# Two projections of a gated convolution as one Strassen product in natural layout

### Which function is being tuned?

```python
h = rms_norm(x, attn_norm)
proj = h @ w_in
h_c = proj[..., 0:512]
b_g = proj[..., 512:1024]
c_g = proj[..., 1024:1536]
...
u = c_g * h_c
y = lax.conv_general_dilated(u, conv_w[:, None, :], window_strides=(1,),
    padding=[(CONV_K - 1, 0)], dimension_numbers=("NWC", "WIO", "NWC"),
    feature_group_count=CONV_WIDTH)
return (b_g * y) @ w_out
```

### Which lines change?

The four halves of the weights of `hc` and `cg` become the quarters of one 1024 x 1024 matrix, and [hc, cg] = h times that matrix is computed by seven products of four matmuls of 512 columns, tokens on the partitions. GpSimd makes four sums of weights, `pair_sum`, ahead of those of the gates; the sums of activations are those that the gates use already. The products 3 and 5 are added onto the bank of product 0, and product 4 onto that of product 2. ScalarE copies four products into rows, VectorE adds the three others to them (`pair_add`) and multiplies the rows. TensorE then turns the result by eight transposes of 128 x 128 behind the blocks of `bg`, and ScalarE copies it to `hc` in the layout of before. The order of the loads changes with it.

```diff
--- before.py
+++ after.py
@@ -192,7 +192,13 @@
                 p.add((name, l, j), "act")
         for j in (0, 2, 1, 3, 4, 5):
             p.add(("z", l, j), "act")
-        for name, by in (("hc", "act"), ("bg", "act"), ("cg", "dve"), ("latT", "dve")):
+        for k in Y_ORDER:
+            by = "dve" if k in (0, 3, 5) else "act"
+            if k in (3, 5, 4):
+                p.place(("g", l, k), by, p.jobs[("g", l, {3: 0, 5: 0, 4: 2}[k])][1])
+            else:
+                p.add(("g", l, k), by)
+        for name, by in (("bg", "act"), ("uT", "act"), ("latT", "dve")):
             for j in range(2):
                 p.add((name, l, j), by)
         for j in range(6):
@@ -277,9 +283,11 @@
 
     units = []
     for l in range(DEPTH):
-        for name in ("vs", "lat", "qs", "ks", "hc", "bg", "cg"):
+        for name in ("vs", "lat", "qs", "ks"):
             units += [(name, l, h) for h in range(2)]
-        units += [("gs", l, 0), ("gx", l, 0), ("gb", l, 0), ("gq", l, 0)]
+        units += [("gs", l, 0), ("gx", l, 0)]
+        units += [("hc", l, 0), ("cg", l, 0), ("cg", l, 1), ("hc", l, 1), ("bg", l, 0), ("bg", l, 1)]
+        units += [("gb", l, 0), ("gq", l, 0)]
         for b in BRANCHES:
             units += [("gate", l, 4 * b + h) for h in (0, 2, 1, 3)]
             units += [("wy", l, 2 * b + h) for h in range(2)]
@@ -298,7 +306,9 @@
 
 
 def unit_end(name, l, i):
-    if name in ("qs", "ks", "vs", "lat", "hc", "bg", "cg"):
+    if name in ("hc", "cg"):
+        return ("g", l, {"hc": (5, 6), "cg": (3, 4)}[name][i])
+    if name in ("qs", "ks", "vs", "lat", "bg"):
         return (name, l, 1)
     if name == "gate":
         return ("p", l, i // 4, (5, 6, 3, 4)[i % 4])
@@ -546,6 +556,8 @@
         y_act_sums = sem("y_act_sums")
         y_weight_sums = sem("y_weight_sums")
         y_used = sem("y_used")
+        pair_weight_sums = sem("pair_weight_sums")
+        pair_ready = sem("pair_ready")
         added = sem("added")
         rt_a = sem("rt_a")
         rt_b = sem("rt_b")
@@ -692,6 +704,8 @@
         def y_quarters(src):
 
             return [src[:, 2 * k:2 * k + 2, t * P:(t + 1) * P] for t in range(2) for k in range(2)]
+
+        pair_rows = [area[:, a0:a0 + 512] for a0 in (mark + 2 * CB * T, mark, mark + 2 * CB * T + 512, mark + 512)]
 
         def work_rows(l):
 
@@ -915,6 +929,26 @@
                     pool.wait_ge(weight_sums, n)
 
                 wait_slot(pool, "gx", l)
+
+                def pair_sum(n, dst, x, y):
+
+                    for c in range(HC):
+                        cols = slice(512 * c, 512 * (c + 1))
+                        last = nc.gpsimd.tensor_tensor(dst[:, cols], x[:, cols], y[:, cols], ALU.subtract)
+                    last.then_inc(pair_weight_sums, 1)
+                    pool.wait_ge(pair_weight_sums, 4 * l + n)
+
+                b11, b21, b12, b22 = (unit(name, l, h) for name in ("hc", "cg") for h in range(2))
+                wait_unit(pool, "hc", l, 0)
+                wait_unit(pool, "cg", l, 0)
+                pair_sum(1, b12, b12, b11)
+                wait_unit(pool, "cg", l, 1)
+                pair_sum(2, t2_unit(l), b22, b12)
+                wait_pe(pool, "g", l, 0)
+                pair_sum(3, b11, t2_unit(l), b11)
+                wait_pe(pool, "g", l, 1)
+                pair_sum(4, b21, t2_unit(l), b21)
+                wait_pe(pool, "g", l, 3)
                 for b in BRANCHES:
                     n = 4 * branch_at[(l, b)]
                     b11, b21, b12, b22 = (gate_unit(l, b, i) for i in range(4))
@@ -1042,6 +1076,27 @@
                 if k == WO_BLOCKS - 1:
                     mm.then_inc(pe_done, 1)
 
+            def pair_product(l, k):
+
+                ps = begin("g", l, k)
+                if k == 2:
+                    pe.wait_ge(act_sums, 4 * (l + 1))
+                at = sums(l)
+                left = (hT[:, 0:HC, 0:P], hT[:, HC:DC, 0:P], at[:, 0], at[:, 1], at[:, 3], at[:, 2], hT[:, HC:DC, P:T])[k]
+                if k in (0, 1):
+                    wait_unit(pe, "hc", l, k)
+                elif k == 4:
+                    wait_unit(pe, "cg", l, 1)
+                else:
+                    pe.wait_ge(pair_weight_sums, 4 * l + {2: 1, 3: 2, 5: 3, 6: 4}[k])
+                right = (unit("hc", l, 0), unit("hc", l, 1), unit("cg", l, 0), t2_unit(l), unit("cg", l, 1), unit("hc", l, 0), unit("hc", l, 1))[k]
+                right = right.rearrange("p (c n) -> p c n", c=HC)
+                onto = k in (3, 4, 5)
+                for c in range(HC):
+                    mm = pe.matmul(ps[:, :], left[:, c, :], right[:, c, :], start=c == 0 and not onto, stop=c == HC - 1,
+                                   skip_group_check=True)
+                mm.then_inc(pe_done, 1)
+
             def gate_product(l, b, k):
 
                 ps = begin("p", l, b, k)
@@ -1242,9 +1297,16 @@
                                            qsT[r0:r0 + SBD, h // 2, q0:T], start=True, stop=True)
                             if i == per - 1:
                                 mm.then_inc(pe_done, 1)
-                for name in ("hc", "bg", "cg"):
-                    for j in range(2):
-                        blocks(name, l, name, 0, (name, l, j), j)
+                for k in Y_ORDER:
+                    pair_product(l, k)
+                for j in range(2):
+                    blocks("bg", l, "bg", 0, ("bg", l, j), j)
+                for t in range(TT):
+                    pe.wait_ge(pair_ready, TT * l + t + 1)
+                    ps = begin("uT", l, t)
+                    for c in range(CB):
+                        mm = pe.transpose(ps[:, c * P:(c + 1) * P], pair_rows[2 * t][:, c * P:(c + 1) * P], ident[:])
+                    mm.then_inc(pe_done, 1)
 
                 pe.wait_ge(lat_ready, l + 1)
                 for j in range(2):
@@ -1654,13 +1716,25 @@
                         for i, (c0, c1) in enumerate(((0, QR), (QR, QR + KVR))) for t in range(TT)],
                     [(0, 2, QR), (2, 4, KVR)], lat_ss)
 
+                def pair_copy(k, row, scale=1.0):
+
+                    wait_pe(act, "g", l, k)
+                    done(act.activation(pair_rows[row], B("g", l, k)[:, :], ACT.Copy, scale=scale), "g", l, k)
+
+                pair_copy(1, 0)
                 act.wait_ge(z_abs, l + 1)
                 act.activation(l0[:, :, :], l0[:, :, :], ACT.Exp)
                 link(act.activation(l1[:, :, :], l1[:, :, :], ACT.Exp))
+                pair_copy(2, 2)
                 act.activation(l0[:, :, :], l0[:, :, :], ACT.Ln, bias=1.0)
                 act.activation(l1[:, :, :], l1[:, :, :], ACT.Ln, bias=1.0).then_inc(z_sp, 1)
-                copy_pair("hc", l, hc)
+                pair_copy(4, 1)
+                pair_copy(6, 3, -1.0)
                 copy_pair("bg", l, bg)
+                act.wait_ge(pair_ready, TT * l + TT)
+                for t in range(TT):
+                    wait_pe(act, "uT", l, t)
+                    done(act.activation(hc[:, :, t * P:(t + 1) * P], B("uT", l, t)[:, :], ACT.Copy), "uT", l, t)
 
                 wait_read(act, "cum", l, 5)
                 act.activation(l0[:, :, :], z0[:, :, :], ACT.Exp).then_inc(a_ready, 1)
@@ -2057,9 +2131,21 @@
                     last = dve.tensor_scalar(lat[:, t, QR:QR + KVR], lat[:, t, QR:QR + KVR], nst[:, 5, 2 + t:3 + t], None, ALU.mult)
                 last.then_inc(lat_ready, 1)
 
+                def pair_add(k, row):
+
+                    return dve.tensor_tensor(pair_rows[row], pair_rows[row], B("g", l, k)[:, :], ALU.add)
+
+                wait_pe(dve, "g", l, 0)
+                wait_read(dve, "g", l, 1)
+                done(pair_add(0, 0), "g", l, 0)
                 dve.wait_ge(z_sp, l + 1)
                 dve.scalar_tensor_tensor(out=l0[:, :, :], in0=z0[:, :, :], scalar=0.0, in1=l0[:, :, :], op0=ALU.max, op1=ALU.add)
                 link(dve.scalar_tensor_tensor(out=l1[:, :, :], in0=z1[:, :, :], scalar=0.0, in1=l1[:, :, :], op0=ALU.max, op1=ALU.add))
+                wait_pe(dve, "g", l, 3)
+                wait_read(dve, "g", l, 4)
+                done(pair_add(3, 1), "g", l, 3)
+                so_far()
+                dve.tensor_tensor(pair_rows[0], pair_rows[0], pair_rows[1], ALU.mult).then_inc(pair_ready, 1)
                 keep = before[:, :].unsqueeze(1).to_broadcast([P, H, P])
                 dve.scalar_tensor_tensor(out=l0[:, :, 0:P], in0=l0[:, :, 0:P], scalar=-1.0, in1=keep, op0=ALU.mult, op1=ALU.mult)
                 dve.tensor_scalar(l0[:, :, P:T], l0[:, :, P:T], -1.0, None, ALU.mult)
@@ -2068,18 +2154,18 @@
                 dve.tensor_tensor(z0[:, :, 0:P], z0[:, :, 0:P], hide, ALU.add)
                 link(dve.tensor_tensor(z1[:, :, :], z1[:, :, :], hide, ALU.add))
 
-                for j in range(2):
-                    wait_read(dve, "hc", l, j)
-                    wait_pe(dve, "cg", l, j)
-                    m = hc[:, 2 * j:2 * j + 2, :]
```

(10 more changed lines are left out.)

### Where does the old version spend its time?

How to read it: one execution, slowest core, us unless ns; L and a number is a source line. 1 busy time by engine, 2 the same in 40 slices (tenths; PEclk the granted TensorE clock), 3 DMA queues, 4 the chain that set the end, 5 groups by cost and what they waited for, 6 DMA issues and landing times.

```text
span 991.2 us, 14070 instructions
## 1 busy us (share of the span) xinstructions
PE 919.1 (93%) x5720; PEld 559.9 (56%) x5720; DVE 363.5 (37%) x696; ACT 231.0 (23%) x534; POOL 244.2 (25%) x224
## 2 busy tenths in 40 slices
PE   8999999999997998997999999999999989987885
PEld 5788645454874543544557885464548645444442
DVE  2415535673344121321140436367642342211013
ACT  3132042523231111111120501325232311111012
POOL 0221186697000000000001403866950000000000
PEclk9999999999999998798999999999999999999898
DMA  8963355467759999999999342545686799999995
GB/s 282 350 230 110 113 169 170 147 248 284 296 215 370 422 425 421 425 421 423 364 288 392 138 138 85 180 161 169 255 308 246 268 414 423 423 422 424 422 416 205
DMA packets 90000, 288.88 MB, mean 291 GB/s; under 512 B 17744, under 2 KB 32080, under 8 KB 68048
## 3 DMA queue, kind: packets, MB, share of 16 engines
q1 hardware_dynamic: 89936, 287.97, 76.0%
HBM read 286.90 MB, written 1.05 MB: 291 GB/s over the span
## 4 chain that ended last, share of the span: by engine, by line
PE 75%; DMA 10%; DVE 6%; SPq 5%; issue 1%; POOL 1%; ACT 1%; DVEq 0%; POOLq 0%; ACTq 0%
PE bank L984 14%; PE bank L1060 13%; DMA ring<-in_w_exp_down 7%; PE bank L1116 6%; PE bank L1094 6%; PE bank L1019 6%; PE bank L1000 5%; PE bank L1448 4%; PE bank L1144 4%; PE bank L1133 4%; DMA area<-in_w_exp_down 3%; SPq L817 3%; SPq L812 2%; DVE area L2270 1%; POOL ring L865 1%
## 5 line engine op out<-in xcount | busy, mean ns | idle before, releaser
L913 POOL TENSOR_TENSOR ring<-ring 128x512 f32<-128x512 f32 x96 | 129.1, 1377 | 167.6 <-PE bank L1060 101.4
L984 PE MATMUL bank<-hT,ring 128*128 128x256 f32 x640 | 139.0, 379 | 0.0
L984 PEld LDWEIGHTS bank<-hT,ring 128*128 128x128 f32 x640 | 121.4, 190 | 17.2 <-issue 0.6
L1116 PE MATMUL bank<-ring,area 128*32 128x256 f32 x1376 | 116.2, 390 | 7.8 <-DMA ring<-in_w_exp_up 7.7
L950 POOL TENSOR_TENSOR rope_t<-area 128x128 f32<-128x128 f32 x32 | 12.2, 401 | 397.2 <-PE bank L1473 300.5
L1060 PE MATMUL bank<-ring 128*128 128x512 f32 x192 | 83.8, 594 | 0.0
L1116 PEld LDWEIGHTS bank<-ring,area 128*32 128x32 f32 x1376 | 56.6, 111 | 36.8 <-issue 12.4
L1133 PE MATMUL bank<-ring,area 128*32 128x512 f32 (+1 forms) x356 | 59.7, 625 | 17.0 <-DMA area<-in_w_exp_down 8.5
L1116 PE MATMUL bank<-area 128*32 128x256 f32 x512 | 68.9, 385 | 2.6 <-ACT area L1719 2.5
L1448 PEld LDWEIGHTS bank<-area 128*128 128x128 f32 x512 | 62.5, 200 | 10.5 <-issue 10.5
L1144 PE MATMUL bank<-area 128*128 128x512 f32 (+1 forms) x136 | 63.0, 601 | 5.7 <-DVE area L2281 5.7
(11 more groups left out here) (319 smaller groups left out, 1199.5 us busy)
## 6 DMA issues: line engine op xcount, KB each, us to landing
ring<-in_w_in SPq DMA_DIRECT2D x47, 1024.0 KB, 7.4
ring<-in_w_exp_up SPq DMA_DIRECT2D x44, 1024.0 KB, 17.0
ring<-in_w_exp_gate SPq DMA_DIRECT2D x38, 1024.0 KB, 20.1
ring<-in_w_exp_down SPq DMA_DIRECT2D x35, 1024.0 KB, 19.8
area<-in_w_exp_gate SPq DMA_DIRECT2D x19, 1024.0 KB, 12.5
area<-in_w_exp_down SPq DMA_DIRECT2D x14, 1024.0 KB, 25.6
ring<-in_w_o SPq DMA_DIRECT2D x8, 1024.0 KB, 5.2
area<-in_w_exp_up SPq DMA_DIRECT2D x7, 1024.0 KB, 21.0
```

What stands on the lines that cost most here:

```text
L913: last = nc.gpsimd.tensor_tensor(dst[:, cols], x[:, cols], y[:, cols], ALU.subtract)
L984: mm = pe.matmul(ps[:, b * T:(b + 1) * T], w[c // HC][:, c % HC, c0:c0 + P], hT[:, c, :], start=c == 0, stop=c == DC - 1)
L1116: mm = pe.matmul(ps[mine, 0:FE], xe[:, c, mine], in_unit(name, l, QE * pr + e)[:, c, :], start=c == 0, stop=c == DC - 1, skip_group_check= ...
```

### How fast was the old version?

| | |
|---|---|
| time, median of 3 runs | 991.33 us (991.1 to 991.61) |
| the profiled execution | 992.92 us |
| its span in the profile | 991.2 us |
| TensorE matmul busy | 919.1 us (93%) |
| VectorE busy | 363.5 us (37%) |
| ScalarE busy | 231.0 us (23%) |
| GpSimd busy | 244.2 us (25%) |
| share of TensorE in the chain that ended last | 75% |
| share of DMA in it | 10% |
| matmuls of `blocks` (L984), records, busy | 640, 139.0 us |
| sums of weights on GpSimd (L913), records, busy | 96, 129.1 us |
| mean TensorE clock granted | 0.973 of full |

### What was expected?

TensorE was taken to set the time: 27.8 - 24.0 - 1.0 = 2.8 us gained per layer, less about 1.3 us of waiting, leaves about 1.4 us, 2.8 us in all: 991.3 to 988.5 us. Predicted 988.6 us, range 986.4 to 991.0 us.

### What happened to the run time?

The edit cost 0.95% of the run time.

The kernel after takes 1002.17 us (median of 6 runs, 998.83 to 1003.49) against 991.47 us before in the same comparison: a ratio of 1.0095, 95% interval 1.0079 to 1.011. It is slower by about 9.4 us, where 2.7 us less were forecast (the means of the six runs each lie 9.4 us apart, the medians 10.7 us). The span of the profiled execution is 999.9 us against 991.2 us.

What follows compares the result with a forecast made beforehand.

Steps and rivals of the forecast that it cites:

- The gain of the arithmetic: TensorE, each layer: 27.8 us removed, seven products 24.0 us and eight transposes about 1.0 us added; gain 2.8 us without a wait.
- VectorE's read of product 0 ending at 79.7 us, with 1.3 us of waiting: Ahead of product 3: VectorE's earlier work ends at 79.0 us, products 0 to 2 at 78.4 us; TensorE stands about 1.3 us.
- The strongest way to no gain: VectorE, sharing time with GpSimd's doubled sums, reads product 0 or later ones later; each layer stands 1.5 us longer, giving 991.5 us.
- No wait at the later ones: Waits after product 3: none expected; GpSimd's fourth sum ends near 82.3 us, before product 6 at 86.6 us.
- the later exponentials: Ahead of the cumulative sums: exponentials start 2.6 us later, but are needed only near 109 us.

### Why was the prediction wrong?

**Main cause.** In each layer TensorE waits 4.93 us ahead of the fourth of the seven products (product 3), because VectorE reads product 0 out of the bank too late, and then runs two products at a partly halved clock, 8.93 us against 6.87 us. VectorE is late because nearly each of its short instructions, run beside GpSimd's new sums of weights, takes about as long as one of GpSimd's: ten of them take 10.1 us in place of 2.1 us. With VectorE's reads of products 0 and 3 moved ahead in its program, and all work kept, both losses are gone and the kernel takes 985.99 us against 1002.17 us, 0.45% faster than before (ratio 0.9955, interval 0.9939 to 0.997) in place of 0.95% slower.

**The gain of the arithmetic was right.** The forecast was 2.8 us a layer: 27.8 us for the old blocks less 24.0 us for seven products and 1.0 us for eight transposes. In the trace of the kernel after, the transposes take 0.87 us from start to start. With both reads moved ahead the products take 24.14 us, and the stretch from the first product to the cumulative sums shrinks from 42.20 us before to 39.48 us (65.93 to 105.41 us), 2.7 us a layer or 5.4 us in all; that kernel was measured 4.5 us (3.0 to 6.0) faster than the kernel before.

**The step that failed: VectorE's read of product 0 ending at 79.7 us, with 1.3 us of waiting.** The wait was named, at the right product and for the right reason, and its size was wrong: 4.93 us. The 79.0 us at which VectorE's earlier work ended was carried over from the kernel before unchanged. But in the kernel after, the third and fourth sum of GpSimd start with the end of product 0 and run on for 10.9 us, over the whole of that work. Beside them most of VectorE's short instructions take 1.2 to 1.4 us; with those sums all but left out they take 0.16 to 0.35 us, their chain shrinks from 10.1 us to 2.1 us, and TensorE has no wait in the seven products. With all sums kept, but the third begun only behind that chain, the chain takes 2.1 us as well. The trace of before holds a hint of it. In its timeline, GpSimd's one sum there, 72.45 us and 5.28 us long, ends at 77.73 us, and VectorE's rows around it are:

```profile
76.55 1.21 DVE L1775 TENSOR_SCALAR nst<-nst 128x4 f32<-128x4 f32 x1
77.79 0.17 DVE L1776 TENSOR_TENSOR nst<-nst 128x4 f32<-128x4 f32 x1
77.99 0.35 DVE L2056 TENSOR_SCALAR area<-area,nst 128x256 f32<-128x256 f32 x1
```

One instruction on four elements takes 1.2 us while GpSimd works, and the next of the same size 0.17 us once it has stopped. Two rows are only a hint, the more so as they are two operations, and as in the kernel after the second of them took 0.16 us in the middle of GpSimd's work, at 76.30 us, just where one of GpSimd's eight had ended (74.97 + 1.27 = 76.24 us). But with both reads moved ahead that same instruction took 1.19 us beside GpSimd, and with the sums all but left out the first took 0.17 us. In the kernel before, the scalings escaped GpSimd's sum by 0.3 us; under two sums that run on for 10.9 us they are stretched like the rest. The Trainium skill, "SBUF — State Buffer", in "Who interferes with whom", says that a VectorE instruction in a mode that uses both its ports and a GpSimd instruction exclude each other, the later one waiting until the other ends, and that a VectorE instruction with two SBUF inputs contends with a GpSimd instruction that reads SBUF. The traces agree: VectorE's instructions in the kernel after last about as long as GpSimd's, 1.2 to 1.4 us against a mean of 1.37 us, and with the third sum begun late, eight GpSimd instructions took 13.02 us beside long VectorE passes, against 9.96 us with VectorE idle.

**The strongest way to no gain was the right mechanism, priced too low.** It said that VectorE shares its time with GpSimd's doubled sums and comes later to the reads, for 1.5 us a layer and 991.5 us in all. It cost 3.6 us more of waiting than forecast, and that sum left the clock out.

**Left out of the sum: the clock.** TensorE was taken to go on at full speed behind a wait. Behind 4.93 us of idle time it was granted 0.50 of full speed, 1.2 GHz, and lost 2.06 us more. That the idle time alone does it is shown by a kernel with the read of product 0 moved ahead, in which TensorE was made to wait although the bank was long free: behind 5.25 us the two products took 8.36 us in one layer and 9.87 us in the other, against 6.87 us. Together the two errors, 3.6 + 2.1 = 5.7 us a layer, turn the forecast gain of 1.4 us into a loss of 4.3 us; 4.4 us were measured.

**"No wait at the later ones" held, but only because the first was so long.** The prediction expected no wait at the products behind product 3. With the read of product 0 alone put first, product 5 waited 4.18 us and ran for 6.17 us in place of 3.43 us, and the kernel took 999.65 us. Two reads lay behind VectorE's stretched work, not one.

**The rest of the path held.** The third and fourth sum were ready before product 6 (at 81.38 us; 82.3 us was forecast, where two sums of 5.28 us behind 71.5 us add up to 82.1 us), the turned result came behind `bg` without a wait, and the cumulative sums were not held up by the later exponentials. The changed order of the loads has hardly anything left to explain: each layer loses 4.4 us between the first product and the cumulative sums, together 8.9 of the 9.4 us measured, and the two profiled spans differ by 8.7 us.

### What carries over to other kernels?

When work is added to GpSimd, don't carry VectorE's durations over: find a VectorE instruction in the trace that runs beside GpSimd and one that doesn't (here 1.2 and 0.17 us for the same size), and price everything that the new work covers at the first. A product that is added onto a bank needs its predecessor read before it starts, so such reads go to the front of the reading engine's queue, all of them: here, moving one turned a wait of 4.93 us at product 3 into one of 4.18 us at product 5. A wait of TensorE for several microseconds is priced with the slow stretch behind it, here 1.5 to 3.0 us on top of about 5 us.

### What did the hardware show unexpectedly?

- The slow-down between VectorE and GpSimd goes both ways: eight GpSimd sums of 512 columns took 9.96 us with VectorE idle, 10.8 to 10.9 us beside VectorE's short instructions, and 13.02 us beside its long passes.
- The price of an idle time of TensorE isn't fixed. Behind 5.25 us, two products lost 1.5 us in one layer and 3.0 us in the other; behind 2.7 us, one product lost nothing in one layer (3.51 us) and 1.6 us in the other (5.08 us).
- Reads of a PSUM bank were not stretched: VectorE's sum of a bank and a row (128 x 512) took 0.67 us in the middle of GpSimd's work (with both reads moved ahead) and 0.69 us without it (with the third and fourth sum all but left out).
